# Thirty bf16 matmuls on a zeroed buffer ahead of the first tile of an eight-core transformer kernel

### What does this kernel compute?

```python
def rms_norm(x, g, eps=EPS):
    xf = x.astype(jnp.float32)
    y = xf * lax.rsqrt(jnp.mean(xf * xf, axis=-1, keepdims=True) + eps)
    return (y * g.astype(jnp.float32)).astype(x.dtype)

def swiglu(x, w_gate, w_up, w_down):
    return (jax.nn.silu(x @ w_gate) * (x @ w_up)) @ w_down
...
    for l in range(DEPTH):
        h = h + 0.5 * swiglu(rms_norm(h, ffn1_norm[l]), ffn1_w_gate[l], ffn1_w_up[l], ffn1_w_down[l])
        hn = rms_norm(h, mix_norm[l])
        if l % 2 == 0:
            ...
            h = h + ab_mixer(hn, ...)
        else:
            ...
            h = h + swa_mixer(hn, ...)
        h = h + 0.5 * swiglu(rms_norm(h, ffn2_norm[l]), ffn2_w_gate[l], ffn2_w_up[l], ffn2_w_down[l])
    h = rms_norm(h, final_norm)
    return h[:, BLOCK:]
```

### Which lines change?

VectorE first fills a [128, 512] bf16 buffer, placed over row buffers that are not yet in use, with zeros. TensorE waits for that and runs 30 matmuls of 512 columns with 128 of its columns as the stationary operand, into the second bank of an auxiliary PSUM buffer; nobody reads the result. Then the first stage begins as before.

```diff
+WARM_UPS = 30
...
         c = [at_rows]
+        warm = place("warm", [P, 512], BF16, c)
+        c = [at_rows]
...
+        warm_ready = sem("warm_ready")
...
+            def warm_up():
+
+                pe.wait_ge(warm_ready, 1)
+                for _ in range(WARM_UPS):
+                    pe.matmul(aux_ps[1][:, 1, :], warm[:, 0:P], warm[:, :], start=True, stop=True)
+
...
+            warm_up()
             for st in stages:
                 if st.kind == "gu":
                     gate_up(st)
...
+            dve.memset(warm[:, :], 0.0).then_inc(warm_ready, 1)
             splits.upto(-W_SLOTS)
             dve.wait_ge(params_in, 16)
             for d in range(KD):
```

### What did one profiled run look like?

The page is one execution under the profiler, slowest core; times in us unless marked ns, Lnnn a source line. Parts: engine busy times, 40 slices in busy tenths (PEclk is TensorE's granted clock), DMA queues, the critical chain, the costliest instruction groups (busy, mean ns, idle before and its releaser), DMA issues.

```text
span 1061.0 us, 17725 instructions; the slowest of 8 cores (1056.1 to 1061.0 us)
## 1 busy us (share of the span) xinstructions
PE 1009.9 (95%) x7336; PEld 936.5 (88%) x7336; DVE 596.8 (56%) x867; ACT 413.5 (39%) x711; POOL 164.4 (15%) x159
## 2 busy tenths in 40 slices
PE   5999999999999999999899999999999999988985
PEld 5999999999999999998676899999999999954631
DVE  5544443243544645556666689897679897642000
ACT  5423231132323213222445566665466665412200
POOL 0000000000000322000001144443244443200000
PEclk9999999999999999999999999999999999998999
DMA  9522331223243123111302397797567787789997
GB/s 269 147 88 92 120 119 61 65 95 98 82 129 110 61 80 99 63 54 40 96 1 60 116 309 221 218 282 233 170 183 223 226 276 245 238 240 310 309 314 224
DMA packets 61183, 168.88 MB, mean 159 GB/s; under 512 B 5168, under 2 KB 25648, under 8 KB 60976
## 3 DMA queue, kind: packets, MB, share of 16 engines
q1 hardware_dynamic: 61104, 167.76, 51.3%
HBM read 167.47 MB, written 0.26 MB: 158 GB/s over the span
## 4 chain that ended last, share of the span: by engine, by line
PE 84%; issue 9%; DVE 4%; DMA 2%; ACT 1%; POOL 0%; SPq 0%; POOLq 0%; DVEq 0%; ACTq 0%
PE tile L601 42%; PE tile L609 22%; PE tile L611 10%; PE aux L814 2%; PE tile L873 1%; DMA h<-x_t 1%; DVE w_lo L1315 1%; PE tile L782 1%; PE aux L619 1%; PE aux L802 1%; DMA raw<-w_gu 1%; PE aux L629 1%; DVE neg_max L1554 0%; PE aux L727 0%; PE tile L784 0%
## 5 line engine op out<-in xcount | busy, mean ns | idle before, releaser
L1048 ACT ACTIVATE w_hi<-raw 128x1024 fp32r<-128x1024 f32 (+2 forms) x155 | 164.6, 1063 | 355.2 <-PE tile L601 324.2
L601 PE MATMUL tile<-xg,w_hi 128*128 128x264 f32 x1760 | 289.4, 287 | 11.3 <-DVE xg L1325 10.4
L601 PEld LDWEIGHTS tile<-xg,w_hi 128*128 128x128 f32 x1760 | 245.5, 190 | 12.0 <-issue 11.1
L1315 DVE TENSOR_TENSOR w_lo<-raw,w_hi 128x1024 fp32r<-128x1024 f32 (+2 forms) x155 | 197.9, 1277 | 50.7 <-ACT w_hi L1048 47.6
L609 PE MATMUL tile<-xg_near,w_hi 128*128 128x416 f32 x720 | 217.0, 367 | 2.0 <-DVE xg_near L1325 1.9
L611 PE MATMUL tile<-xg_near,w_lo 128*128 128x208 f32 x720 | 186.1, 258 | 0.0
L601 PE MATMUL tile<-xg,w_lo 128*128 128x264 f32 x880 | 177.8, 284 | 0.0
L609 PEld LDWEIGHTS tile<-xg_near,w_hi 128*128 128x128 f32 x720 | 134.9, 187 | 3.3 <-DVE xg_near L1325 2.5
L611 PEld LDWEIGHTS tile<-xg_near,w_lo 128*128 128x128 f32 x720 | 137.2, 191 | 0.0
L601 PEld LDWEIGHTS tile<-xg,w_lo 128*128 128x128 f32 x880 | 136.6, 189 | 0.0
L601 PE MATMUL tile<-act_all,w_hi 128*128 128x264 f32 x704 | 113.8, 283 | 0.0
(11 more groups left out here) (282 smaller groups left out, 1130.6 us busy)
## 6 DMA issues: line engine op xcount, KB each, us to landing
raw<-w_gu SPq DMA_DIRECT2D x88, 512.0 KB, 4.3
raw_more<-w_gu SPq DMA_DIRECT2D x53, 512.0 KB, 4.7
raw<-w_dn SPq DMA_DIRECT2D x31, 704.0 KB, 5.0
raw_more<-w_dn SPq DMA_DIRECT2D x17, 704.0 KB, 6.0
w_tails<-w_gu SPq DMA_DIRECT2D x20, 512.0 KB, 14.4
raw<-w_ab SPq DMA_DIRECT2D x17, 512.0 KB, 4.0
raw<-w_abo SPq DMA_DIRECT2D x8, 512.0 KB, 4.1
raw_late<-w_gu SPq DMA_DIRECT2D x8, 512.0 KB, 8.5
```

Source lines behind the costliest of these rows:

```text
L601: mm = pe.matmul(pair[:, bank, 0:HALF_T], wt, x[:, part, bank * HALF_T:(bank + 1) * HALF_T], start=start and n == 0, stop=stop and n == 2)
L1048: act.activation(hi, raw, ACT.Copy).then_inc(hi_ready, 1)
L1315: dve.tensor_tensor(lo, raw, hi, ALU.subtract).then_inc(lo_ready, 1)
```

### What were the times without the change?

| | before |
|---|---|
| median of 3 runs | 1062.13 us (1061.84 to 1063.71) |
| profiled execution | 1062.93 us |
| span of its slowest core (core 7) | 1061.0 us |
| spans of the 8 cores | 1056.1 to 1061.0 us |
| TensorE busy | 1009.9 us, 95% of the span |
| VectorE busy | 596.8 us, 56% |
| ScalarE busy | 413.5 us, 39% |
| first real matmul | at 10.37 us |
| mean granted TensorE clock, core 7 | 0.992 |

### What was expected?

The second weight unit on ScalarE and VectorE holds the second tile until 18.50 us, then TensorE works nearly without a gap; the first tile's gain becomes waiting. Sum 0 to -0.4 us, forecast 1061.9 us, range 1060.4 to 1063.8.

### Faster or slower?

The edit cost 1.7% of the run time.

The kernel with the change takes 1080.65 us (median of 4, 1079.86 to 1081.27); the kernel before took 1062.59 us beside it (median of 4, 1061.84 to 1063.71). The ratio is 1.017 with a 95% interval of 1.0156 to 1.0184: 18.1 us slower. The ratios in this document leave out most executions in which one half of the chip (cores 0 to 3 or 4 to 7, a die) ran at a clearly lower clock than the other.

The account below looks back on a forecast made before the run.

Parts of the forecast that it names:

- the gain does not reach the end: Second tile: waits for its weights' lower part until 18.50 us, so about 1.5 us off the first tile becomes longer waiting.
- the floor of about 16.9 us: First tile: VectorE makes the last four blocks of x until 16.10 us, so it can't end before about 16.9 us.
- the room in front of 18.46 us: Between first and second tile: 1.2 us of slack, said to swallow a small overrun of the warm-up.
- the length of the warm-up: Before the first real matmul: some 9 slow and 21 fast warm-ups take about 8.7 us, ending near 9.7, before 10.37.
- The strongest way to slower: Warm-up: zeros never bring the fast pace, 30 matmuls end near 13.9 us, kernel near 1067.7; slower by over 0.2%: 0.08.
- the sum itself: Whole kernel: 0 to -0.4 us, zero on this core's path; cores whose x lands later may win a few tenths.

### Why was the prediction wrong?

**The main cause of the measured outcome.** The prediction gave 1061.9 us; the kernel took 1080.65. The 18 us are a cut of TensorE's granted clock from 1.00 to 0.81 that lasts about 160 us: on the slowest core it held from 23.3 to 182.9 us, and on core 0 from 14.6 to 174.2 us. It falls on cores in pairs (0 and 1, 2 and 3, and so on), and below an execution counts as cut when a pair has a mean clock under 0.98. TensorE does 372 matmuls in 50 us there and 417 outside, and 160 x (1 - 372 / 417) is 17.3 us. As TensorE bounds the kernel after 18.5 us, the loss goes to the end (the six cut cores have spans 16.7 us longer on average than before), and one cut pair of cores among four is enough, because the slowest core counts. In the four measured executions 12 of 16 pairs were cut, in each at least two.

**Is it the change that brings the cut?** In the comparison above all four executions with the change were slow by it, while the four of the kernel before lay between 1061.84 and 1063.71 us; by chance alone four and none would come once in 70 times. Which chip or chips these eight ran on is not on record. With the unaltered change beside the kernel before on another occasion, on one chip, it was 6 of 6 against 1 of 12, which chance would give about once in 2,650 times. On a further chip it was 6 of 12 against 8 of 23, where no difference shows. On yet another it went the other way, 2 of 10 against 10 of 19, and with the buffer filled with a pattern instead of zeros 0 of 10. So the change brings the cut on at least one chip and not on all, and on one it goes with fewer cuts.

Which property of it brings the cut is open. A full-pace start of the first tile is not enough by itself: both cores of two pairs had it in a profiled execution on the chip with 6 of 6 and kept 0.991 to 0.996; on two other chips seven and all eight cores of a profiled execution had it and none was cut. A kernel with 70 warm-ups, whose first tile started late and at the full pace (at 19.46 us on core 0), was cut in 1 of 4 executions. Thirty zeroed matmuls followed by a pause, so that the first tile began at the slow pace, were cut in 0 of 4. Six warm-ups, with the slow start kept, were cut in 1 of 10 and 2 of 12, on chips where the kernel before was cut in 4 of 19 and 8 of 23. Nor is a slow start a protection: the kernel before has it, and was cut in 10 of 19 on one chip. That a start which loads the chip harder sets off the cut would fit the chip with 6 of 6, but does not fit that one. None of the variants ran on a chip that cuts the 30 nearly always, so the mechanism is neither shown nor refuted.

**Right: the gain does not reach the end.** The first tile runs at the full pace (0.72 us for four matmuls instead of 1.22), and tile 1 still waits for the lower part of its weights. On core 7, which escaped the cut, tile 1 starts at 18.40 us instead of 18.50, and the wait in front of it grew from 0.38 to 1.31 us. The first tile ends there at 17.09 us (18.40 - 1.31), close to the floor of about 16.9 us that the scaled blocks of x were said to set. One figure slipped: the room in front of 18.46 us was called 1.2 us, but by the prediction's own floor it is 18.46 - 16.9, about 1.6 us.

**Right: the length of the warm-up.** 8.7 us were forecast, scaled by columns; 8.10 to 9.60 us were measured on the eight cores. The strongest way to slower, that zeros never bring the fast pace, did not happen: the last 20 or so of the 30 run at it on core 2, and between about 16 and 22 on the others.

**Wrong: the sum itself, and the case that it left out.** The prediction added "0 to -0.4 us" and took it that from 18.50 us on TensorE works as before, so that only a late start could cost time. That step failed. The pace after 18.50 us was taken as given, while it hangs on the granted clock, which the work before can change. The windows of the kernel before could not have shown this, since they read 1.00 from 0 to 400 us. What the runs showed in its place is the cut: 372 instead of 417 matmuls in 50 us for 160 us, 17.3 us. But one clue was in reach: the sum had only 0.4 us to win and left the clock of the other 1040 us out of the downside. The Trainium skill, "TensorE: Matmul & The Clock Gate", Part 1, tells of a peak-current limiter that takes a whole die to 13/16 of the clock within about 5 to 20 us of a third core on it starting dense matmuls. The traces agree with the level (0.81) and roughly with the delay (4.2 and 12.4 us after the first real matmul on cores 0 and 2; which core was the third is not known). They do not agree that the whole die is taken (in the profiled execution of the change, cores 6 and 7 kept 0.990 and 0.996 beside cores 4 and 5), nor that the cut lasts as long as the load: it ended after 160 us while TensorE stayed 50 of 50 us busy. Nor does every execution of an all-core kernel meet it: most executions of the kernel before show no cut. Whether this limiter is what cut the clock here is not shown.

**Wrong in size: nothing gained where no cut fell.** Among uncut executions the change took 1065.3 against 1063.6 us on one chip and 1066.3 against 1064.9 on another, 1.4 to 1.7 us slower instead of 0 to 0.4 faster. Six warm-ups cost 0.3 and 1.4 us on two chips. This is under 0.2% and stays unexplained: the kernel before has no profile from those chips.

### What carries over to other kernels?

Warming TensorE up pays only if the first tile is bounded by TensorE to its end; look at what releases the second tile before you spend anything on the first. With the first tile held back until the second tile's weights were ready, 70 warm-ups that kept the full pace took 1072.3 us and 30 that lost it took 1075.5, so there the pace was worth 3.2 us; in front of the tile that waits for x it was worth nothing that showed. On all eight cores the pace of the whole kernel hangs on the granted clock, so a change in the first 20 us is to be judged by the clock of every core over the whole span and on more than one chip: a loss of 17 us can stand behind a possible gain of 0.4. Compare how often executions are cut as well as their medians; of four executions all or none can be cut. Where the kernel before is cut too, a count on one chip does not carry over to another: here three chips gave three different answers.

### What was not expected of the hardware?

- The granted clock has a level of 0.81 beside 0.50 and 1.00. A cut of this kind lasted 160 us (14.6 to 174.2 and 23.3 to 182.9 us), with TensorE busy throughout it and after it.
- It falls on pairs of cores (0 and 1, 2 and 3, ...). In the profiled execution of the change the pair 0 and 1 was cut 8.7 us earlier, by its own time, than core 2, and the pair 6 and 7 not at all. Executions over 1100 us are of another kind: both pairs of one die (cores 0 to 3 or 4 to 7) are low together, and the time lost is three to seven times as long.
- Chips differ: the kernel before was cut in 1 of 12, 4 of 19, 8 of 23 and 10 of 19 executions on four chips. With the change it was 6 of 6 on the first of these, 6 of 12 on the third and 2 of 10 on the fourth.
- On core 6 TensorE stood idle for 2.20 us behind the warm-ups, and the clock then fell to 0.50 (12 to 14 us), so a warm-up can be lost when x lands late. The same followed idle stretches of 2.37 and 2.40 us on one core each of two other profiled executions.
